# Two hybrid encoder layers on one core: a 160-byte filler tensor is replaced by a 32-byte one further back

### What is the reference?

```python
def reference(x, mem, ...):
    for l in range(DEPTH):
        x = layer_norm(ALPHA * x + 0.5 * swiglu(x, ffn_w12[l, 0], ffn_w3[l, 0]), ...)
        y = hybrid_mixer(x, ...)      # gated DeltaNet | RG-LRU | chunked band attention
        x = layer_norm(ALPHA * x + y, ...)
        x = layer_norm(ALPHA * x + memory_cross_attention(x, mem, ...), ...)
        x = layer_norm(ALPHA * x + 0.5 * swiglu(x, ffn_w12[l, 1], ffn_w3[l, 1]), ...)
    return x

def swiglu(x, w12, w3):               # D_FF = 2816
    g, u = jnp.split(x @ w12, 2, axis=-1)
    return (jax.nn.silu(g) * u) @ w3
```

### What does the change do?

Two filler tensors that no instruction reads or writes. `par_fill` (40 float32, 160 bytes per partition) is taken out; `line_fill` (8 float32, 32 bytes) is put in behind `rms_w`. No instruction is added, removed or moved; only addresses change.

```diff
         const = sb("const", [P, CONST])
         par = sb("par", [P, PAR])
-        sb("par_fill", [P, 40])
         tmp = [sb(f"tmp{n}", [P, SEQ]) for n in range(4)]
         y_sum = sb("y_sum", [P, SEQ])
         sq_sum = sb("sq_sum", [P, SEQ])
         ones = sb("ones", [P, P])
         mean_w = sb("mean_w", [P, P])
         eps_rms = sb("eps_rms", [P, 1])
         eps_l2 = sb("eps_l2", [P, 1])
         eps_0 = sb("eps_0", [P, 1])
         stat = sb("stat", [P, 5, CH])
         rooted = sb("rooted", [P, 1])
         rms_w = sb("rms_w", [P, 1])
+        sb("line_fill", [P, 8])
```

### What does the profiler show before the change?

One profiled execution on the slowest core, in us unless ns is written; L12 is line 12 of the kernel. 1 busy time (PEld: TensorE's weight loads), 2 busy tenths in 40 slices (PEclk: granted clock), 3 DMA queues, 4 the chain that ended last, 5 costly groups with the idle time before them and its releaser, 6 DMA issues.

```text
span 3373.3 us, 42235 instructions
## 1 busy us (share of the span) xinstructions
PE 3170.0 (94%) x14648; PEld 2558.5 (76%) x14648; DVE 1564.6 (46%) x1950; ACT 726.4 (22%) x1293; POOL 1757.8 (52%) x1003
## 2 busy tenths in 40 slices
PE   6999998889999899999999999988999998999997
PEld 5888765678888767888778887656888887778885
DVE  3332445765545536332343324558555464443323
ACT  1110113422221222111021102233222212221101
POOL 5666552433346655666666674324333557456663
PEclk9999999999999999999999998998999999999998
DMA  3223221111122222323222332102111223223231
GB/s 133 94 99 100 85 87 38 58 55 51 54 79 90 87 86 72 103 95 100 98 89 93 100 102 89 63 32 69 51 57 51 87 86 105 73 75 99 93 106 50
DMA packets 78865, 272.62 MB, mean 81 GB/s; under 512 B 8177, under 2 KB 12561, under 8 KB 78737
## 3 DMA queue, kind: packets, MB, share of 16 engines
q1 hardware_dynamic: 73504, 264.27, 23.6%
q10 hardware_dynamic: 5088, 5.96, 0.6%
q0 software_dynamic: 144, 0.66, 0.0%
HBM read 268.73 MB, written 2.12 MB: 80 GB/s over the span
## 4 chain that ended last, share of the span: by engine, by line
PE 81%; DVE 9%; issue 5%; POOL 2%; ACT 2%; DMA 0%; DVEq 0%; POOLq 0%; ACTq 0%; SPq 0%
PE acc L544 70%; PE aux L544 9%; POOL wl L529 1%; DVE dc L1633 1%; DVE sq_sum L1535 1%; POOL wh L527 1%; DVE xl L1500 1%; DVE dc L1631 1%; PE aux L707 1%; DVE xf L1555 0%; DVE y_sum L1529 0%; DMA raw<-in_stream 0%; DVE sc L1595 0%; ACT tmp L1134 0%; DVE sc L1609 0%
## 5 line engine op out<-in xcount | busy, mean ns | idle before, releaser
L527 POOL TENSOR_SCALAR wh<-raw 128x1024 fp32r<-128x1024 f32 x496 | 538.1, 1085 | 1525.8 <-PE acc L544 771.6
L529 POOL TENSOR_TENSOR wl<-raw,wh 128x1024 fp32r<-128x1024 f32 x496 | 1220.4, 2461 | 41.5
L544 PE MATMUL acc<-xh,wh 128*128 128x512 f32 x2432 | 995.7, 409 | 79.8 <-POOL wl L529 35.6
L544 PE MATMUL acc<-xh,wl 128*128 128x512 f32 x2432 | 963.8, 396 | 0.0
L544 PE MATMUL acc<-xl,wh 128*128 128x512 f32 x2432 | 963.4, 396 | 0.0
L544 PEld LDWEIGHTS acc<-xh,wh 128*128 128x128 f32 x2432 | 465.8, 192 | 215.9 <-issue 70.4
L544 PEld LDWEIGHTS acc<-xh,wl 128*128 128x128 f32 x2432 | 466.0, 192 | 101.8
L544 PEld LDWEIGHTS acc<-xl,wh 128*128 128x128 f32 x2432 | 466.6, 192 | 91.2 <-issue 2.9
L544 PE MATMUL acc<-hh,wh 128*128 128x512 f32 x704 | 273.9, 389 | 0.0
L544 PE MATMUL acc<-hl,wh 128*128 128x512 f32 x704 | 273.9, 389 | 0.0
L544 PE MATMUL acc<-hh,wl 128*128 128x512 f32 x704 | 273.9, 389 | 0.0
(11 more groups left out here) (266 smaller groups left out, 3783.1 us busy)
## 6 DMA issues: line engine op xcount, KB each, us to landing
raw<-in_stream SPq DMA_DIRECT2D x496, 512.0 KB, 3.4
xf<-in_xT SPq DMA_DIRECT2D x1, 2048.0 KB, 10.0
bias<-rel_scratch ACTq DMA_DIRECT2D x2, 1024.0 KB, 5.9
mraw<-in_memT ACTq DMA_DIRECT2D x2, 1024.0 KB, 5.5
out_xT<-xf SPq DMA_DIRECT2D x1, 2048.0 KB, 7.1
gate_w<-in_gate_w ACTq DMA_DIRECT2D x2, 512.0 KB, 3.5
const<-in_const POOLq DMA_DIRECT2D x1, 640.0 KB, 8.0
sc<-in_ba_w ACTq DMA_DIRECT2D x2, 256.0 KB, 2.6
```

Source lines behind the costliest of these rows:

```text
L527: pool.tensor_scalar(wh[:, s, :], raw[:, s, :], 1.0, 0.0, ALU.mult, ALU.add).then_inc(hi_step, 1)
L529: pool.tensor_tensor(wl[:, s, :], raw[:, s, :], wh[:, s, :].bitcast(F32), ALU.subtract).then_inc(unit_split, 1)
L544: return pe.matmul(out, w, x, start=start, stop=stop, skip_group_check=True)
```

### How long did it take before?

| | before |
|---|---|
| time, median of 3 runs | 3371.8 us (3370.57 to 3375.11) |
| profiled execution, its own time | 3375.11 us |
| profiled execution, its span | 3373.3 us |
| TensorE matmul (PE) busy | 3170.0 us, 94% |
| TensorE weight load (PEld) busy | 2558.5 us, 76% |
| GpSimd (POOL) busy | 1757.8 us, 52% |
| VectorE (DVE) busy | 1564.6 us, 46% |
| ScalarE (ACT) busy | 726.4 us, 22% |
| chain that ended last, by engine | PE 81%, DVE 9%, issue 5%, POOL 2%, ACT 2% |
| HBM read | 268.73 MB, 80 GB/s over the span |

### Did it help?

Slower: a run takes 0.51% more time than it did.

| | before | after |
|---|---|---|
| time, median | 3371.85 us (3366.3 to 3375.57, 6 runs) | 3390.52 us (3383.37 to 3394.1, 6 runs) |
| profiled execution, span | 3373.3 us | 3390.2 us |
| TensorE busy (PE) | 3170.0 us | 3187.3 us |
| mean granted TensorE clock | 0.967 | 0.969 |

The ratio is 1.0051, 95% interval 1.0041 to 1.0061: the change costs about 17 us (0.0051 of 3371.85). The two medians in the table, of 6 runs each, are 18.7 us apart.

The account below looks back on a forecast made before the run. The prediction took TensorE to bound the kernel, busy for 3170.0 of 3373.3 us. Its terms, 0 each on TensorE, VectorE and ScalarE, left 3371.8 us, given as 3372 us, with a range of 3364 to 3385 us.

Parts of the forecast that it names:

- TensorE bounds the kernel.: Whole kernel: TensorE is busy for 3170.0 of 3373.3 us and holds 81% of the chain that ended last.
- stay where they were or move by 128 bytes: TensorE's large products on `xh`, `xl`, `hh` and the weight slots: such address moves were counted in a TensorE term of 0.
- The term of the sum for TensorE: TensorE's part in the likeliest case: 0, as no row showed a wide operand at 32 modulo 64.
- VectorE: nothing from new starts.: VectorE's reads and writes at starts changed from 0 to 32 modulo 64: expected change 0.
- The long subtraction beside GpSimd: VectorE's 2.85 us subtractions while GpSimd's 2.40 us `wl` runs: a collision in time, in which no address enters.
- The way to the other side: DeltaNet inverse, serial steps: TensorE reads `tmp` 10% slower, 14 us of 142.0 on the chain, giving 3386 us.
- The range: Whole kernel's time: 3364 to 3385 us, around a forecast of 3372 us.
- slower by over 0.2%: Whole kernel's time: one of three outcomes, chance 0.25, beside 0.68 for within 0.2% and 0.07 for faster.

### Why was the prediction wrong?

The main cause: removing the 160 bytes and adding 32 further back moved `hh`, `hl` and all tensors behind them by 128 bytes, while the weight slots `wh` and `wl` stayed. (`hh` and `hl` are the high and low part of the FFN's inner activations, which TensorE streams; `wh` and `wl` are those of the weights.) TensorE's large fp32r matmuls, which stream 512 columns while weights are loaded for the next one, take longer when the moving operand and the weights start 128 bytes apart modulo 256. On `hh` and `hl` the spacing went from 226.7 to 233.3 ns, which over 2112 matmuls is 14.1 us; the products on `mh`, `oh`, `yah` and their low parts (960 matmuls) went from a median of 389 to one of 392 to 394 ns, by group. At 3 to 5 ns each that is, as an estimate, another 3 to 5 us, and 17 to 19 in all, against 17 by the ratio. On `ych` (384 matmuls) the change is unclear: the medians are 397 to 395, 393 to 393 and 389 to 393 ns. Moving that tail alone by 128 bytes, with everything else in place, gave 3388.5 us. In 12 us in which TensorE worked alone, with all other engines and the DMA idle, the spacing was 226.7 ns before and 233.3 after, so no other engine's traffic is behind it.

- **"TensorE bounds the kernel."** Right: its busy time rose by 17.3 us and the span of the profiled execution by 16.9.
- **The large products "stay where they were or move by 128 bytes", so they cost 0.** This is the step that failed. The prediction named the move and priced it at nothing, since 128 bytes keep every start at 0 modulo 64. It asked how each operand is aligned by itself and never how two operands of one instruction stand to each other. When all tensors were moved by 128 bytes together, the time was that of the kernel before (3370.35 us); when the weight slots and everything behind them were moved and `xh` and `xl` stayed, the products on `xh` and `xl` slowed down and the kernel took 3412.23 us. The term of the sum for TensorE was 17 us, not 0.
- **VectorE: nothing from new starts.** Right. The prediction argued from a convolution that reads and writes 4 to 12 bytes off an aligned start and is no slower for it (745 against 752 ns); that held for whole tensors too: the operation on `tmp` and `acc` had a median of 687 ns before and 688 after. The long subtraction beside GpSimd stayed too, 2834 and 2838 ns.
- **The way to the other side: TensorE reads `tmp` 10% slower at 32 modulo 64, 3386 us.** Its time was near the measured 3390.52 us, its mechanism wrong. `aux<-tmp` kept its median of 275 ns, and with the `tmp` group alone at the new addresses the kernel took 3370.69 us. A time that comes out near does not confirm the reason behind it.
- **The range**, 3364 to 3385 us, ended 5 us below the result, and 1 us below the 3386 us of its own other side. The one group that was taken to be exposed was `aux<-tmp`; the 3456 large matmuls on tensors that the change moves by 128 bytes were left out. They run back to back (TensorE idle for 0.0 us before those on `hh` and `hl`), so each ns on them is on the chain. The outcome, slower by over 0.2%, had been given a chance of 0.25.

The Trainium skill, page "SBUF — State Buffer", section "Who interferes with whom", gives TensorE two read ports, one for the moving operand and one for the weight load, calls them independent, and says that TensorE never waits on anyone. Here the spacing of matmuls changed from 226.7 to 233.3 ns by addresses alone, with the operations, their order and the granted clock (0.967 and 0.969) the same. The measurement decides: TensorE loses time by where its two operands stand to each other, while no other engine or DMA uses SBUF, so by these runs its two reads are not free of each other. What inside SBUF or TensorE makes them meet isn't shown by these runs.

### What carries over to other kernels?

Where a stream of fp32r matmuls with 512 moving columns and a weight load for each bounds the kernel, write down the byte start of the moving tensor and of the weight tensor modulo 256, and keep the two equal; the fillers here took at most 256 bytes of a partition and cost no time by themselves, and 128 bytes of difference cost 2.5 to 3% of every such matmul here. A small tensor that is added, dropped or resized ahead of a big one is such a change, so compare the spacing of matmuls (not only their busy time) before and after it. When a change only moves addresses, list every pair of operands whose distance changes, before asking about any alignment by itself.

### What did the runs show of the hardware?

- For fp32r matmuls with 512 moving columns the cost goes with the distance between moving operand and weights: 0 and 256 bytes gave 14.96 us per down tile of 66 matmuls, 64 gave 15.11 and 128 gave 15.40. At 64 it isn't even over the pairs: medians of 394, 392 and 388 ns for `hh,wh`, `hh,wl` and `hl,wh`, against 389 at 0. Distances below 64, and 192, weren't tried.
- It comes whichever side moves: with the weight slots moved and `xh` in place, the median of `acc<-xh,wh` was 395 ns against 389 with everything moved together. In the cross-attention's value product the weight slot is the moving operand (`wl`) and the memory (`meh`) is the stationary one; moving `meh` by 128 bytes raised its median from 389 to 393 ns, and where both moved together it was 389.
- With 256 moving columns the distance cost nothing: `acc<-meh,wh`, also fp32r, has a median of 283 ns at 0 bytes apart (before), 282 at 128 (after) and 280 at 64.
- Plain fp32 matmuls didn't show it: `acc<-tmp,mraw` has a median of 592 ns with `tmp` and `mraw` 0 bytes apart modulo 256 (before), 224 apart (after) and 96 apart (the `tmp` group moved alone).
- A start at 32 modulo 64 cost neither VectorE (688 ns), nor ScalarE (597 ns for `tmp<-acc`, 598 before), nor TensorE (275 ns for `aux<-tmp`) anything.
